# First block's attentions: the probabilities' normalisation moved from VectorE to ScalarE

### What is the reference?

```python
def token_mixer(h, ...):                       # first stack, once in each of 2 layers
    z = h @ w_in
    q_lat, kv_lat, k_rope, qkv_b, conv_in, gate_logits = split(z)
    ...
    o_a = causal_attention(q_full, k_full, v_a)           # 8 heads, keys of width 96
    o_a = o_a.transpose(0, 2, 1, 3).reshape(B, S, 512) @ w_mla_o
    o_b = moba_attention(q_b, k_b, qkv[2])                # 8 heads, width 64, one block of 256
    o_b = o_b.transpose(0, 2, 1, 3).reshape(B, S, 512) @ w_moba_o
    u = causal_depthwise_conv(glu_a * sigmoid(glu_g), conv_dw_w, conv_dw_b)   # 31 taps
    o_c = silu(layer_norm(u)) @ w_conv_pw2 + b_conv_pw2
    g = sigmoid(gate_logits.reshape(B, S, 3, D_MODEL))
    return (g[:, :, 0] * o_a + g[:, :, 1] * o_b + g[:, :, 2] * o_c) @ w_out

def causal_attention(q, k, v):                 # in blocks of 128 queries
    s = where(kpos <= qpos, q @ k.T * scale, -inf)
    return softmax(s) @ v
```

### What does the change do?

In the first stack's attentions (two key blocks, J == 2) VectorE ends a task with the reciprocals. ScalarE multiplies the two blocks of probabilities of task t-1 by them, in place, as two activations with a scale, behind the exponentials of task t and ahead of the gates' functions and the copy of the transposed probabilities. TensorE's transposes wait for ScalarE there. The second stack's attention (J == 1) is as before.

```diff
--- before.py
+++ after.py
@@ -961,7 +961,10 @@
                     if 2 <= t < tasks + 2:
                         s = t - 2
                         out = take_bank((p, "pt", s))
-                        pe.wait_ge(vector_done, V.at((p, "p", s)))
+                        if p[0][0] == "b1":
+                            pe.wait_ge(scalar_done, A.at((p, "p", s)))
+                        else:
+                            pe.wait_ge(vector_done, V.at((p, "p", s)))
                         blocks_ = blocks_of(p)
                         for b in range(blocks_):
                             transposed(out[:, b * P:(b + 1) * P], probs[:, s % 2, b * P:(b + 1) * P],
@@ -1540,10 +1543,20 @@
                       .then_inc(scalar_done, A.mark((p, "e", t) if b == J - 1 else None))
                 A.found[("read", (p, "s", t))] = A.found[(p, "e", t)]
 
+            def normalised(p, t):
+
+                act.wait_ge(vector_done, after(V, (p, "r", t)))
+                for b in range(2):
+                    kept = probs[:, t % 2, keys_of(2, b)]
+                    nc.scalar.activation(kept, kept, ACT.Copy, scale=stat[:, t % 2, 6 + b:7 + b])\
+                      .then_inc(scalar_done, A.mark((p, "p", t) if b else None))
+
             def attention(p, tasks, J, scale, out_of, between=lambda t: None, split_out=False):
                 for t in range(tasks + 2):
                     if t < tasks:
                         softmax(p, t, J, scale(t))
+                    if J == 2 and 1 <= t <= tasks:
+                        normalised(p, t - 1)
                     between(t)
                     if t >= 1 and t - 1 < tasks:
                         s = t - 1
@@ -2147,6 +2160,9 @@
                     dve.wait_ge(scalar_done, after(A, (p, "e", t)))
                     st = stat[:, t % 2, :]
                     step(nc.vector.reciprocal(st[:, 6:6 + J], st[:, 2:2 + J]))
+                    if J == 2:
+                        V.found[(p, "r", t)] = (V.n, V.unit)
+                        return
                     for b in range(J):
                         kept = probs[:, t % 2, keys_of(J, b)]
                         nc.vector.tensor_scalar(kept, kept, st[:, 6 + b:7 + b], None, ALU.mult)\
```

### What does the profiler show before the change?

How to read it: one execution, slowest core, us unless ns; L and a number is a source line. 1 busy time by engine, 2 the same in 40 slices (tenths; PEclk the granted TensorE clock), 3 DMA queues, 4 the chain that set the end, 5 groups by cost and what they waited for, 6 DMA issues and landing times.

```text
span 2668.9 us, 38810 instructions
## 1 busy us (share of the span) xinstructions
PE 2618.6 (98%) x15786; PEld 2247.1 (84%) x15786; DVE 1740.5 (65%) x2575; ACT 1093.5 (41%) x1699; POOL 67.7 (3%) x59
## 2 busy tenths in 40 slices
PE   8999999999999999999999999999999999999998
PEld 4789889887898898878888888888898888887997
DVE  5678777646787777666664358655667655476554
ACT  3545366534544665322233433212342222346543
POOL 0000000000000000100001010000000000100000
PEclk9999999999999999999999999999999999989999
DMA  8652467655535675454442214443435444222553
GB/s 328 220 204 97 154 210 249 216 198 189 198 104 174 216 258 190 153 210 174 153 171 87 95 64 158 166 150 142 150 119 189 181 152 148 92 98 72 170 185 112
DMA packets 120736, 440.10 MB, mean 165 GB/s; under 512 B 13296, under 2 KB 14704, under 8 KB 120176
## 3 DMA queue, kind: packets, MB, share of 16 engines
q1 hardware_dynamic: 120560, 437.63, 46.9%
HBM read 436.53 MB, written 1.05 MB: 164 GB/s over the span
## 4 chain that ended last, share of the span: by engine, by line
PE 90%; DVE 6%; ACT 2%; DMA 1%; issue 1%; SPq 0%; DVEq 0%; ACTq 0%
PE ps L668 23%; PE ps L670 23%; PE ps L669 23%; PE ps L672 14%; PE ps L665 5%; PE ps L666 2%; DVE area L2359 1%; DVE rests L1939 1%; DMA ring<-stream 1%; ACT heads L1409 0%; PE ps L680 0%; DVE work L2152 0%; DVE stat L2141 0%; DVE rs L2000 0%; DVE rt L2047 0%
## 5 line engine op out<-in xcount | busy, mean ns | idle before, releaser
L668 PE MATMUL ps<-h_split,heads 128*128 128x256 f32 (+1 forms) x3192 | 1032.0, 323 | 11.3 <-DVE rests L1939 7.8
L670 PE MATMUL ps<-h_split,rests 128*128 128x256 f32 (+1 forms) x3192 | 1015.2, 318 | 0.0
L669 PE MATMUL ps<-h_split,heads 128*128 128x256 f32 (+1 forms) x3192 | 1015.0, 318 | 0.0
L1939 DVE TENSOR_TENSOR rests<-ring,heads 128x1024 fp32r<-128x1024 f32 x548 | 666.6, 1233 | 211.7 <-ACT heads L1409 205.1
L1409 ACT ACTIVATE heads<-ring 128x1024 fp32r<-128x1024 f32 x548 | 567.8, 1055 | 467.1 <-PE ps L670 214.5
L668 PEld LDWEIGHTS ps<-h_split,heads 128*128 128x128 f32 x3192 | 610.0, 191 | 95.6 <-ACT rt L1576 15.1
L669 PEld LDWEIGHTS ps<-h_split,heads 128*128 128x128 f32 x3192 | 610.4, 191 | 41.9 <-issue 1.9
L670 PEld LDWEIGHTS ps<-h_split,rests 128*128 128x128 f32 x3192 | 609.9, 191 | 41.0
L668 PE MATMUL ps<-hid_split,heads 128*128 128x512 f32 (+1 forms) x660 | 236.7, 359 | 0.0
L670 PE MATMUL ps<-hid_split,rests 128*128 128x512 f32 (+1 forms) x660 | 235.8, 357 | 0.0
L669 PE MATMUL ps<-hid_split,heads 128*128 128x512 f32 (+1 forms) x660 | 235.7, 357 | 0.0
(11 more groups left out here) (231 smaller groups left out, 2600.4 us busy)
## 6 DMA issues: line engine op xcount, KB each, us to landing
ring<-stream SPq DMA_DIRECT2D x822, 512.0 KB, 4.0
consts<-constants SPq DMA_DIRECT2D x1, 1728.0 KB, 11.2
x_sb<-x_in SPq DMA_DIRECT2D x1, 1024.0 KB, 11.8
x_sb<-ctx_in SPq DMA_DIRECT2D x1, 1024.0 KB, 4.8
out<-area SPq DMA_DIRECT2D x1, 1024.0 KB, 4.8
consts<-constants SPq DMA_DIRECT2D x1, 704.0 KB, 9.5
cols<-columns SPq DMA_DIRECT2D x1, 538.5 KB, 10.1
cols<-columns SPq DMA_DIRECT2D x1, 157.5 KB, 2.3
```

Of the source, the lines that this page charges most:

```text
L668: nc.tensor.matmul(out, lhsT[0], rhs[0], start=first, stop=False)
L669: nc.tensor.matmul(out, lhsT[0], rhs[1], start=False, stop=False)
L670: ins = nc.tensor.matmul(out, lhsT[1], rhs[0], start=False, stop=last)
L1939: nc.vector.tensor_tensor(rests[:, u % RING, :], ring[:, u % RING, :], as_f32(heads[:, n % HEADS_RING, :]), ALU.subtract)\
```

### How fast was the old version?

| | |
|---|---|
| time, median of 3 runs | 2670.13 us (2669.91 to 2670.93) |
| the profiled execution's own time | 2670.64 us |
| its span | 2668.9 us |
| TensorE busy | 2618.6 us, 98% |
| VectorE busy | 1740.5 us, 65% |
| ScalarE busy | 1093.5 us, 41% |
| GpSimd busy | 67.7 us, 3% |
| chain that ended last | PE 90%, DVE 6%, ACT 2%, DMA 1% |
| granted TensorE clock, mean | 0.994 |

### What did the forecast say?

It took TensorE, nearly full behind the leading VectorE, as the bound: 6.6 us of idle time to win, against new waits for later probabilities. Sum -2 to +6 us, likeliest +2, gave 2672 us, range 2664 to 2682.

### Faster or slower?

Change in run time: +0.25%.

| | before | after |
|---|---|---|
| time, median | 2671.02 us (8 runs, 2669.15 to 2674.64) | 2678.12 us (8 runs, 2675.94 to 2680.91) |
| ratio after to before, 95% interval | | 1.0025 (1.0015 to 1.0035) |
| span of the profiled execution | 2668.9 us | 2679.1 us |
| TensorE, VectorE, ScalarE busy | 2618.6, 1740.5, 1093.5 us | 2620.9, 1726.6, 1113.3 us |
| first scores to first output product, layer 0 | 72.97 us | 77.00 us |

The kernel became slower by 0.25%, about 7 us. VectorE lost 13.9 us of busy time and ScalarE gained 19.8 us. (Busy time counts overlapping instructions once, so VectorE's loss is less than the 17.6 us of its multiplies.) The profiled execution after the change is the slowest of its eight (2680.91 us), so its 10 us over the span before are more than the typical loss. Of them 4.0 and 5.8 us lie in the two attentions.

What follows compares the result with a forecast made beforehand.

Steps and rivals of the forecast that it cites:

- What VectorE's relief could give: First block's two attentions: of 17.6 us taken from VectorE, only TensorE's idle 3.36 and 3.27 us, 6.6 in all, is winnable.
- Where the waits would be: Tasks with no gate products behind them, about five places a layer, where TensorE would wait for the normalised probabilities.
- one wait would replace another: At about five places a layer, a wait of some 0.6 to 1.0 us replaces the present one of 0.90.
- How long they would be: Tasks without gate products: a 2.5 us chain against about 1.9 us of TensorE work, so waits of 0.6 to 1.0 us.
- small waits: At the start, where there are hardly any waits now, new small ones would appear; no size given.
- Each within a few tenths: At about five places a layer, each new wait differs from the one it replaces by a few tenths of a us.
- The sum of -2 to +6 us: Whole kernel: the change in time from all terms together, likeliest +2 us.
- The multiplies: ScalarE's two added copies a task: 0.6 us for both, about 10 us a layer, fitting under 64 us.
- The begin of the chain: From the scores' end: about 0.8 us to the negated maximum, then 1.1 and 0.6, together 2.5; 0.4 more behind an output copy.
- The first such task: Not set apart in size: about 1.9 us of TensorE's transposes, values and scores as cover, and small waits at the start.

### Why was the prediction right in kind and too small in size?

**The main cause.** The change made the kernel slower by 0.25% (2678.12 against 2671.02 us), because the normalised probabilities of a task now come later to TensorE: ScalarE multiplies them behind the next task's exponentials, and VectorE takes their reciprocals, as before, behind the next task's maxima. TensorE's waits for them grew from 3.4 to 7.3 us in the first layer and from 3.3 to 7.5 in the second. With the same work on the same engines, but the multiplies put ahead of the exponentials and the reciprocals ahead of the maxima, the waits were 1.4 and 2.3 us, and the kernel took 2665.95 us, 0.17% less than before the change. So it is the order, and not ScalarE's added load, that made it slower. The multiplies put ahead of the exponentials, with the reciprocals left behind the maxima, gave 2673.52 us: that takes back 4.6 of the 7 us, and the rest goes with the reciprocals' order, which is older than the change and now holds up ScalarE. With the multiplies done by no engine at all the kernel took 2664.58 us, only 1.4 us less than in the better order.

**What VectorE's relief could give: right.** The prediction held that of the 17.6 us of multiplies taken from VectorE only TensorE's idle time could be won, 6.6 us in both layers, though VectorE led the chain. With the multiplies left out altogether the kernel took 6.5 us less than before, and TensorE was busy for 63.98 of 64 us. The Trainium skill's page "Perfetto Trace Analysis", section "Optimizing Scalar/DVE Operations", says that offloading to ScalarE may make sense if VectorE is saturated. The runs agree under a condition: VectorE was busy for 60.7 of 64 us, the move cost 7 us as it was ordered, and the kernel with the move in the other order took 5 us less than the one without it.

**Where the waits would be: right.** The prediction named the tasks with no gate product behind them, about five a layer. There were five a layer, all on ScalarE's multiplies. It also saw that one wait would replace another: at four of the five places TensorE had waited for VectorE before, 0.61 to 0.96 us each in the first layer. The fifth was new.

**How long they would be: too short; this is the step that failed.** The prediction put 0.6 to 1.0 us on each and "small waits" on the start; the trace of the changed kernel has 1.96, 1.07, 1.41, 1.43 and 1.47 us in the first layer. "Each within a few tenths" of the wait before it failed too: they grew by 1.35, 1.07, 0.51, 0.47 and 0.59 us. From that came the likeliest 2672 us, hardly a change, where 2678.12 was measured. The sum of -2 to +6 us missed the loss of 7.1 us; the time lies inside the stated range of 2664 to 2682 us only because that range was wider than the sum. Three terms were short:

- The multiplies. They were estimated at 0.6 us for the two, from a plain copy out of PSUM of 128x256 in 0.38 us; they took 0.80 us. Even the pair of one column each took 0.48 us, so most of it is a fixed cost that the plain copy didn't show. The Trainium skill's page "ScalarE: Activation LUTs", section "What ACT_TABLE_LOAD costs", gives 186 ns and 0.833 ns a column for an ACTIVATE with immediate operands, 93 ns more for a pointer operand, and 93 ns of overlap back to back. By that an estimate for the two with a pointer as scale is 386 + 492 - 93 = 785 ns, and 467 ns for one column each; the trace, with 0.80 and 0.48 us, agrees.
- The begin of the chain. The sum let the maxima begin as the scores end. In the trace of the changed kernel VectorE was still at a weight's rests at all five places of the first layer, and began the maxima 0.54, 0.34, 0.20, 0.52 and 0.55 us after the scores' end. At the third of them the late begin and the longer multiplies, 0.2 us each, make up the difference between the predicted 1.0 us, with an output copy in front, and the measured 1.41. At the first place, with the multiplies put ahead of the exponentials, ScalarE sat idle for 1.02 us for a reciprocal that stood behind such maxima, and TensorE waited 1.66 us.
- The first such task. It has no values' products for TensorE yet, so that only 1.2 us of TensorE's work cover the wait in place of 1.9; it became the longest, 1.96 and 2.14 us, where 0.61 us stood before.

**What of the wait is order and what is length.** With the multiplies cut to one column, which leaves their place as it is and 0.48 of their 0.80 us, the waits were 4.6 us a layer and the time 2674.01 us; with them whole but ahead of the exponentials, 4.2 and 4.7 us and 2673.52. Each alone takes back some 4 to 5 us of the 7 lost. The reciprocals put ahead of the maxima as well took the waits from 8.9 to 3.7 us over both layers and the time down by another 7.6 us; in the profiled executions some 1.5 us of that are TensorE's clock (below). So order alone removes 11.1 of the 14.8 us of waiting after the change. The length counts too: in the order of the change, 0.32 us less for each pair took 2.7 us off a layer's waits.

**What stays open.** The better order was run only with the multiplies on ScalarE. What it would give with them left on VectorE was not measured, so how much of the 5 us below the kernel before is due to the move, and how much to the order alone, is not shown. Nor were the reciprocals put ahead of the maxima by themselves. The added waits are 3.9 and 4.2 us, 8.1 us in all; the difference of the medians is 7.1 us, with an interval of about 4 to 9. The profiled execution after the change also lost some 1.5 us to TensorE's clock in the second layer (below); whether every execution did is not shown. Outside the two attentions the profiled executions of the six kernels differ by up to 5 us, which no run here explains.

### What carries over to other kernels?

Before work is moved to an engine with room, ask when its result will be ready, not only whether it fits. A short operation in a row behind the next task's long ones comes later than they do: here the reciprocals of a task were ready at 221.8 us, and its multiplies began at 222.9 us, as the next task's exponentials ended. Put what another engine waits for ahead of work for a later task, in the rows of both engines that make it. Where a nearly full engine stands behind the leading one, take its idle time as the bound on what the leading one's relief can give: here 6.6 us, of which leaving the multiplies out gave 6.5.

### What did the runs show of the hardware?

TensorE's clock fell after the longest wait, in the second layer only. The changed kernel's stretches of 2 us about the first long wait of the second layer (726.3 to 728.4 us), and of the first layer (196.5 to 198.5 us):

```profile
core 0: us, PE busy (x) PEld busy (x) DVE busy (x) ACT busy (x) POOL busy (x), PEclk, DMA share, GB/s
196.00:198.00 2.00, 0.51 (x4) 0.34 (x2) 1.90 (x8) 1.48 (x7) 0.00 (x0) 1.00 0.75 238
...
200.00:202.00 2.00, 2.00 (x19) 2.00 (x18) 0.45 (x3) 1.95 (x5) 0.00 (x0) 1.00 0.03 12
...
726.00:728.00 2.00, 0.29 (x3) 0.15 (x1) 1.90 (x8) 1.31 (x6) 0.00 (x0) 1.00 0.84 268
728.00:730.00 2.00, 1.56 (x11) 1.59 (x12) 1.90 (x7) 1.78 (x6) 0.00 (x0) 0.81 0.57 227
730.00:732.00 2.00, 2.00 (x11) 2.00 (x10) 0.46 (x3) 1.92 (x5) 0.00 (x0) 0.50 0.01 4
732.00:734.00 2.00, 2.00 (x16) 2.00 (x16) 1.17 (x1) 0.00 (x0) 0.00 (x0) 0.84 0.00 0
```

After the wait of 2.14 us the granted clock is 0.50, the lower of its two levels (1.2 GHz), and 11 matmuls run in 2 us where 19 did at 1.00. After the first layer's wait of 1.96 us it stayed at 1.00. The second layer's attention took 78.72 us against the first's 77.00, with 0.2 us more of waiting; the other 1.5 us are what the clock cost, as TensorE was busy there for 70.68 us with the matmuls that took 69.14 us in the first layer. With the multiplies ahead of the exponentials it was alike: 0.53 from 726 to 728 us, behind a wait of 2.12 us in the second layer, and 1.00 behind one of 1.66 us in the first; TensorE was busy for 70.70 and 69.16 us in the two attentions. So a wait can cost more than its length.
